# Reordering the row jobs of a feed-forward loop, with six load buffers, moved stores and a moved search step, in a one-layer decoder step

## The chip, the cores and the metric

The kernel runs on one core of a Trainium2 chip. The metric is the device time of one launch in microseconds (us), the median over runs. Engines are named as in the profile: PE is TensorE, DVE is VectorE, ACT is ScalarE, POOL is GpSimd and SP is SyncE.

## What is computed

One inference step of a decoder layer on 1024 prompt tokens and 8 x 8 sample tokens (1088 tokens in all), model width 1024, in float32: a half-step feed-forward block, a token mixer (sparse attention and a gated delta rule side by side), and a second half-step feed-forward block, each with a residual and a layer norm.

```python
def swiglu(x, w_gate, w_up, w_down):
    return (jax.nn.silu(x @ w_gate) * (x @ w_up)) @ w_down

def ffn_half_step(x, w_gate, w_up, w_down, g, b):
    return layer_norm(DEEP_ALPHA * x + 0.5 * swiglu(x, w_gate, w_up, w_down), g, b)

def reference(...):
    xp = ffn_half_step(xp, ffn1_w_gate[l], ffn1_w_up[l], ffn1_w_down[l], ln1_g[l], ln1_b[l])
    q, k, v, qi, ki, wi, qkv, z, b_g, a_g = mix_projection(xp, w_in[l], pos_p)
    att = dsa_prompt(q, k, v, qi, ki, wi)          # indexer scores, top 256 keys, attention over these
    gdn, s_new, c_new = gdn_branch(qkv, z, b_g, a_g, ...)   # conv, chunked gated delta rule, gate silu(z)
    xp = mixer_residual(xp, att, gdn, w_o[l], ln2_g[l], ln2_b[l])
    ...
    xp = ffn_half_step(xp, ffn2_w_gate[l], ffn2_w_up[l], ffn2_w_down[l], ln3_g[l], ln3_b[l])
```

The sample tokens (xs) go through the same steps, over a paged cache of 4096 keys.

D_FF is 2816: 22 blocks of 128 rows of w_down.

## The kernel before

One program runs stage after stage: first feed-forward block (about 30 to 809 us, with part one up to 564), projection (816 to 1256), sample delta rule, indexer of the samples (`index_sample`, to 1413), `delta_prompt`, `attend_prompt`, `attend_sample`, mixer output, second feed-forward block (2139 to 2924, with part one up to 2649). Matmuls in float32 are done as three products of a high and a low part, so every operand is split by ACT (high) and DVE (low).

**`ffn_two`** is both feed-forward blocks (`first` is true in the first). *Part one* has 22 phases; even phases make a gate block pair, odd phases an up block pair. A phase is seven products (a Strassen scheme on 2 x 2 blocks), each of 24 matmuls at L480, on the PSUM banks 0, 1, 2, 0, 1, 2, 3. ACT copies the first product out (first_p, L693), which sets bank 0 free for the fourth product; DVE adds the second to it (sum_v, L989), which sets bank 1 free for the fifth; third_p is L705; DVE's further sums are L1000 to L1025. After an even phase ACT computes the Silu of the gate (L736); after an odd phase DVE multiplies (L1035) and forms the pieces of h, which SP stores as seven transfers to scratch_h in the following even phase. L1000 of an even phase waits until they have landed.

Beside the phases run *row jobs*, in a list by `row_jobs` (L136). A "w" job takes a block of w_down: POOL loads it in two transfers into `raw_h` (L426), ACT sums its rows (L666, two instructions), DVE forms four differences of it (`form_w`, L913 to L918), and POOL stores these (L422) to scratch_w, for part two. An "o" job (first block only) takes a block of w_o: POOL loads it (L431; one transfer of 512 KB, or two of 256 KB for the first four), ACT sums its rows (L660), and nothing else follows. All jobs share one buffer. POOL loads job b once job b-1 has been summed and, if that was a w, formed and its store issued. `row_jobs` also deals the jobs out: the first job of a phase is summed by ACT in the middle of that phase (behind L705 and a high part) and formed by DVE ahead of L1025; the second is summed at the end of the phase ahead of the Silu and formed at the start of the next phase, ahead of sum_v. The first block has o0 to o7, then w0 to w21, two jobs in phases 0 to 8 and one in each of 9 to 20; the second has one w in each phase, two in phase 20. Phase 21 has none. The loads of x blocks (L440) hang on the first job of phases 4 to 11. In phase 21 the row sums are scaled to means (`row_meant`) and joined by DVE (`join_means`) ahead of L989.

*Part two* is 88 down units. Its operand is h, loaded back by POOL (`split_load`, L406) into buffers given by `split_slot`, split by ACT (L679) and DVE (L958), multiplied at L508. The first eight loads use two buffers by turns, later ones four others. SP loads the weights (`down_rows`, L332), four units ahead, ACT splits them (L621, L635). In the second block the results are turned by PE (L519, L527), normalised, and stored as rows; SP issues the five stores of the second token half between its weight loads, each after a wait for `rows_made` (L381, L385), and those of the first half at the end (L392), after POOL has shifted two of them (L456).

**`project`** runs 28 blocks of matmuls (L93), and beside them the prompt's key search, bit by bit: a bit is a compare on DVE (L2806) and ACT (L2851), and an update (L2856 to L2858, L2838). `SEARCH_BITS` (L1252) says how many bits go with which block. POOL stores the blocks of q, qkv and z (L1396); ACT copies z out as L1504, behind the bits of its block. At the end POOL waits for all these stores.

**`index_sample`** ends on DVE with the start of the sample search (pad, `begin`, the multiplication by the sign, pad; L2750 to L2753). **`delta_prompt`** begins on DVE with tables (L2136, L2239 to L2243) and then waits for `totals`; POOL clears two tiles meanwhile (L1900). **`attend_prompt`** loads z back on POOL.

Of the kernel before, what the change touches and what calls it, by code (L numbers as in the profile page):

```python
# [25 lines left out]
KT = D // P  # L26
# [109 lines left out]
def row_jobs(first):  # L136

    jobs = [("o", k) for k in range(KT)] if first else []
    jobs += [("w", b) for b in range(FB)]
    phases, at = [], 0  # L140
    for q in range(PHASES - 1):
        n = 2 if first and q < 9 else 1
        phases.append(list(range(at, min(at + n, len(jobs)))))
        at += n
    phases[-1] = list(range(phases[-1][0], len(jobs)))
    phases.append([])
    return jobs, phases
# [42 lines left out]
def split_slot(e):  # L190

    return e % 2 if e < AHEAD else 2 + e % 4
# [12 lines left out]
def ffn_two(nc, name, w_gate, w_up, w_down, res, homes, raws, ident, ones_mean, h_d, x_d, ws_d, fresh=None, store=None,  # L205
# [3 lines left out]
    with ExitStack() as ctx:  # L209
# [22 lines left out]
        raw_of += [plain[:, spare + a * TOKS:spare + (a + 1) * TOKS] for a in range(4)]  # L232
        x_parts = [plain[:, spare + (4 + 4 * a) * TOKS:spare + (8 + 4 * a) * TOKS] for a in range(2)]
# [75 lines left out]
        def _(sp):  # L309
# [58 lines left out]
            for n in range(DOWN_UNITS):  # L368
# [8 lines left out]
                if n - 2 in turn_at:  # L377
                    u = turn_at[n - 2]
                    t0, w = HALF_TILES[1][u]
                    sp.wait_ge(s["rows_made"], u + 1)  # L380
                    sp.dma_start(out_rows(t0, w), row_of(1, u)[0:w, :]).then_inc(s["rows_out"], 16)  # L381
            if not first:
                sp.wait_ge(s["rows_made"], 5)
                t0, w = HALF_TILES[1][4]
                sp.dma_start(out_rows(t0, w), row_of(1, 4)[0:w, :]).then_inc(s["rows_out"], 16)  # L385
# [7 lines left out]
                sp.wait_ge(s["rows_out"], 16 * 10)  # L393

        @block.gpsimd
        def _(pool):
            def split_load(e):
                i, c = divmod(SPLIT_ORDER[e], PAIRS)
                before = [d for d in range(e) if split_slot(d) == split_slot(e)]
                if before:  # L400
                    pool.wait_ge(s["split"], before[-1] + 1)
                if e == AHEAD:
# [13 lines left out]
            for b, (kind, row) in enumerate(jobs):  # L416
# [15 lines left out]
                if b in stream_at:  # L432
# [7 lines left out]
                    pool.dma_start(total if k == 0 else streamed, x_d[k]).then_inc(s["x_in"], 16)  # L440
            pool.wait_ge(s["w_formed"], 4 * FB)
            pool.wait_ge(s["row_summed"], len(jobs))
            pool.dma_start(ws_d[:, PAIRS - 1, :, 256:512].rearrange("f p c -> p f c"), w_forms).then_inc(s["w_stored"], 16)
            for e in range(7 * PAIRS):
# [7 lines left out]
            else:  # L452
                for n, u in enumerate((1, 3)):
# [148 lines left out]
        def _(act):  # L602
# [79 lines left out]
            def phase(q):  # L682
                if q >= 1:
# [10 lines left out]
                if q == PHASES - 1:  # L694
                    act.wait_ge(s["row_summed"], len(jobs))
# [13 lines left out]
                if jobs_of[q]:  # L709
                    row_sum(jobs_of[q][0])  # L710
# [21 lines left out]
                for b in jobs_of[q][1:]:  # L732
# [113 lines left out]
        def _(dve):  # L846
# [120 lines left out]
            def phase(q):  # L967
# [10 lines left out]
                if q == PHASES - 1:  # L978
# [3070 lines left out]
```

## Time and profile before

| what | us |
|---|---|
| median of 3 runs | 2921.61 |
| lowest and highest run | 2918.32, 2927.92 |
| the profiled execution's own time | 2926.03 |
| its span | 2924.3 |
| PE busy in it | 2618.6 (90%) |
| DVE busy | 1968.5 (67%) |
| ACT busy | 1199.8 (41%) |
| POOL busy | 408.6 (14%) |

A row of a timeline gives start, duration, engine, line, operation, tiles and shape, the number of like instructions run together (x2), and in brackets the time that the engine was idle before it and who ended that. A row of the waits gives the total, the number of times and the longest. L numbers are lines of the kernel before.

### The profile page before, as it was taken

What the parts mean: (1) busy time and instruction counts of PE and PEld (TensorE: products, weight loads), DVE (VectorE), ACT (ScalarE), POOL (GpSimd) and SP (SyncE); (2) the same over time, 40 slices, a digit from 0 to 9 for tenths busy, and PEclk for the clock granted to TensorE, in tenths of its full rate; (3) what the DMA queues carried; (4) which work ended last, traced back from release to release, by engine and by line L of the source; (5) the groups of instructions that cost most, each with busy time, mean ns of one, the idle gap of its engine ahead of it and who ended that gap; (6) DMA issues with size and microseconds to landing.
All of it is one profiled execution on the core that took longest, in us unless ns stands there. A gap on an engine that the chain in (4) does not pass through costs nothing. (4 is left out here: it accounts for less than half of the span.)

```text
span 2924.3 us, 50073 instructions
## 1 busy us (share of the span) xinstructions
PE 2618.6 (90%) x18865; PEld 2389.2 (82%) x18865; DVE 1968.5 (67%) x3421; ACT 1199.8 (41%) x2204; POOL 408.6 (14%) x687
## 2 busy tenths in 40 slices
PE   5987999999989999968798788798959999998997
PEld 5987999999988799943588655466959999998997
DVE  6666777756665678847777668554577787776565
ACT  3423333344433457712354544353143333334444
POOL 0011111121100000006000000374001111012110
PEclk8998999999989999958899999899969999999999
DMA  5444534576431122225111110487123544447663
GB/s 182 133 165 156 174 120 161 171 233 208 114 117 40 50 72 70 90 75 131 44 30 33 30 45 23 134 239 223 30 83 128 186 164 159 132 155 237 179 199 107
DMA packets 288900, 367.11 MB, mean 126 GB/s; under 512 B 64479, under 2 KB 208559, under 8 KB 288662
## 3 DMA queue, kind: packets, MB, share of 16 engines
q1 hardware_dynamic: 209206, 195.84, 21.5%
q0 software_dynamic: 48768, 156.82, 16.7%
q10 hardware_dynamic: 30688, 11.27, 1.5%
q8 instruction: 151, 2.47, 0.3%
q14 instruction: 87, 0.71, 0.1%
HBM read 262.75 MB, written 101.07 MB: 124 GB/s over the span
## 5 line engine op out<-in xcount | busy, mean ns | idle before, releaser
L480 PE MATMUL ffn_ps<-home_form_hi,ffn_w_hi 128*128 128x272 f32 x2464 | 523.1, 294 | 90.5 <-DVE home_form_lo L943 45.4
L480 PE MATMUL ffn_ps<-home_form_hi,ffn_w_lo 128*128 128x272 f32 x2464 | 518.6, 293 | 0.0
L480 PE MATMUL ffn_ps<-home_form_lo,ffn_w_hi 128*128 128x272 f32 x2464 | 517.1, 292 | 0.0
L480 PEld LDWEIGHTS ffn_ps<-home_form_hi,ffn_w_hi 128*128 128x128 f32 x2464 | 397.6, 193 | 95.4 <-issue 93.7
L508 PE MATMUL ffn_ps<-home_splits,ffn_w_hi 128*128 128x272 f32 x2464 | 416.1, 291 | 9.8 <-DVE second_res L1025 3.8
L480 PEld LDWEIGHTS ffn_ps<-home_form_lo,ffn_w_hi 128*128 128x128 f32 x2464 | 397.1, 193 | 0.0
L480 PEld LDWEIGHTS ffn_ps<-home_form_hi,ffn_w_lo 128*128 128x128 f32 x2464 | 393.4, 193 | 0.0
L508 PEld LDWEIGHTS ffn_ps<-home_splits,ffn_w_hi 128*128 128x128 f32 x2464 | 351.4, 190 | 13.8 <-DVE second_res L1025 4.0
L508 PE MATMUL ffn_ps<-home_splits,ffn_w_lo 128*128 128x272 f32 x1232 | 255.9, 289 | 0.0
L508 PEld LDWEIGHTS ffn_ps<-home_splits,ffn_w_lo 128*128 128x128 f32 x1232 | 194.0, 189 | 0.0
L621 ACT ACTIVATE ffn_w_hi<-ffn_w_lo_plain 128x512 fp32r<-128x512 f32 x88 | 55.3, 629 | 236.5 <-DVE ffn_w_lo_plain L866 175.8
L884 DVE TENSOR_TENSOR ffn_w_lo<-ffn_w_lo_plain,ffn_w_hi 128x512 fp32r<-128x512 f32 x88 | 60.9, 693 | 105.6 <-ACT ffn_w_hi L621 105.6
L406 POOL DMA_DIRECT2D home_plain<-scratch_h x138 | 74.1, 537 | 311.4 <-DVE home_splits L958 300.8
L2851 ACT ACTIVATE first_res<-main_scores_p,main_top_cand 128x768 bf16<-128x768 f32 (+2 forms) x96 | 99.0, 1034 | 33.5 <-DVE main_top_cand L2838 33.5
L958 DVE TENSOR_TENSOR home_splits<-home_plain,home_splits 128x544 fp32r<-128x544 f32 x138 | 99.2, 719 | 0.5
L93 PE MATMUL proj_ps_a<-first_x_hi,proj_w_hi 128*128 128x364 f32 x336 | 80.8, 350 | 14.4 <-DVE proj_w_lo L1642 14.0
L679 ACT ACTIVATE home_splits<-home_plain 128x544 fp32r<-128x544 f32 x138 | 88.8, 644 | 0.6 <-DMA home_plain<-scratch_h 0.6
L666 ACT ACTIVATE ffn_raw_h<-ffn_raw_h 128x512 f32<-128x512 f32 x88 | 54.3, 620 | 78.3 <-DMA ffn_raw_h<-in_ffn_w_down 78.3
L93 PEld LDWEIGHTS proj_ps_a<-first_x_hi,proj_w_hi 128*128 128x128 f32 x336 | 58.9, 197 | 26.9 <-issue 18.2
L426 POOL DMA_DIRECT2D ffn_raw_h<-in_ffn_w_down x88 | 62.7, 714 | 125.1 <-POOLq L4014 110.9
L93 PE MATMUL proj_ps_b<-first_x_hi,proj_w_hi 128*128 128x364 f32 x336 | 78.0, 340 | 1.7 <-DVE proj_w_lo L1642 1.7
L621 ACT ACTIVATE ffn_w_hi<-ffn_w_two 128x512 fp32r<-128x512 f32 x44 | 27.7, 630 | 121.3 <-DVE ffn_w_two L860 121.3
(709 smaller groups left out, 5468.3 us busy)
## 6 DMA issues: line engine op xcount, KB each, us to landing
home_plain<-scratch_h POOLq DMA_DIRECT2D x138, 272.0 KB, 3.3
ffn_raw_h<-in_ffn_w_down POOLq DMA_DIRECT2D x88, 256.0 KB, 4.5
scratch_h<-first_res SPq DMA_DIRECT2D x55, 272.0 KB, 3.2
scratch_h<-second_res SPq DMA_DIRECT2D x55, 272.0 KB, 3.1
scratch_h<-home_plain SPq DMA_DIRECT2D x44, 272.0 KB, 3.3
first_ffn_raw_g<-in_ffn_w_gate SPq DMA_DIRECT2D x11, 1024.0 KB, 5.6
first_ffn_raw_u<-in_ffn_w_up SPq DMA_DIRECT2D x11, 1024.0 KB, 5.6
scratch_w<-first_res POOLq DMA_DIRECT2D x22, 512.0 KB, 3.4
```

The lines of the kernel that those rows point to most:

```text
L93: last = pe.matmul(out[:, s, 0:USED[s]], w(k), x(k)[:, s * SL:s * SL + USED[s]], start=start and n == 0 and p == 0, stop=stop and n == len ...
L406: pool.dma_start(raw_of[split_slot(e)], h_d[i, c]).then_inc(s[f"h_in{split_slot(e)}"], 16)
L426: pool.dma_start(chunk[:, j], w_down[0, bass.ts(row // 2 * 2 + j, P), :].rearrange("p (i c) -> p i c", i=2)[:, :, (row % 2) * 256:(row % 2 ...
L480: last = pe.matmul(ps[:, 2 * b + a, 0:QT], w[:, n % RING, k * P:(k + 1) * P], forms[i][x][:, k, a * QT:(a + 1) * QT], start=k == 0 and p = ...
L508: last = pe.matmul(ps[:, 2 * m + a, 0:QT], w[:, unit % RING, at * P:(at + 1) * P], splits[:, h, x, a * QT:(a + 1) * QT], start=c == 0 and ...
L621: act.activation(four(w_hi[:, n % RING, :]), src, ACT.Copy).then_inc(whi_done, 1)
L666: ins = act.activation(part, part, ACT.Identity, accum_out=row_part[:, k % 2, at:at + 1])
L679: act.activation(splits[:, g % (2 * PAIRS), 0, :], raw_of[split_slot(e)], ACT.Copy).then_inc(s["split_high"], 1)
L884: dve.tensor_tensor(four(w_lo[:, n % RING, :]), src, four(w_hi[:, n % RING, :]).bitcast(F32), ALU.subtract).then_inc(wlo_done, 1)
L958: dve.tensor_tensor(splits[:, h, 1, :], raw_of[split_slot(e)], splits[:, h, 0, :].bitcast(F32), ALU.subtract).then_inc(s["split"], 1)
L2851: act.activation(self.part(dump, i), self.score(i), ACT.Sign, bias=self.candidate(i), accum_out=self.count[:, i:i + 1]).then_inc(act_count ...
```

## The change

- `row_jobs`: the list of the first block becomes w0, o0, w1, o1, ..., w7, o7, w8, ..., w21. Two jobs (one w, one o) in phases 0 to 7, one in 8 to 20, and w21 in phase 21, in both blocks. In phase 21 ACT sums w21 right behind L693 and DVE forms it ahead of `join_means`.
- `split_slot`: the first eight loads of part two use six buffers (6, 7, 0, 1, 8, 9, 6, 7), four of them new and in place of the x streams and the w forms. The first two loads are issued ahead of the waits for the last form and the last w store; the fifth waits until all w stores have landed.
- The five row stores of the second half move from SP to POOL, behind all of POOL's split loads, with a semaphore of their own.
- `SEARCH_BITS`: one bit fewer with block 27 (the last), one more with block 16.
- The last two z stores of the projection are no longer waited for at its end; POOL waits for them in `attend_prompt`.
- The start of the sample search moves from the end of `index_sample` to `delta_prompt`, behind L2243 and ahead of the wait for `totals`.

```diff
 def row_jobs(first):
-    jobs = [("o", k) for k in range(KT)] if first else []
-    jobs += [("w", b) for b in range(FB)]
+    jobs = []
+    for b in range(FB):
+        jobs.append(("w", b))
+        if first and b < KT:
+            jobs.append(("o", b))
     phases, at = [], 0
     for q in range(PHASES - 1):
-        n = 2 if first and q < 9 else 1
+        n = 2 if first and q < KT else 1
         phases.append(list(range(at, min(at + n, len(jobs)))))
         at += n
-    phases[-1] = list(range(phases[-1][0], len(jobs)))
-    phases.append([])
+    phases.append(list(range(at, len(jobs))))
     return jobs, phases
...
 def split_slot(e):
-    return e % 2 if e < AHEAD else 2 + e % 4
+    return (6, 7, 0, 1, 8, 9, 6, 7)[e] if e < AHEAD else 2 + e % 4
...
+        raw_of += [flat[:, at:at + TOKS] for at in (6912, 6912 + TOKS, 4368, 4368 + TOKS)]
...
-                if n - 2 in turn_at:
-                    u = turn_at[n - 2]
-                    t0, w = HALF_TILES[1][u]
-                    sp.wait_ge(s["rows_made"], u + 1)
-                    sp.dma_start(out_rows(t0, w), row_of(1, u)[0:w, :]).then_inc(s["rows_out"], 16)
             if not first:
-                sp.wait_ge(s["rows_made"], 5)
-                t0, w = HALF_TILES[1][4]
-                sp.dma_start(out_rows(t0, w), row_of(1, 4)[0:w, :]).then_inc(s["rows_out"], 16)
...
-                sp.wait_ge(s["rows_out"], 16 * 10)
+                sp.wait_ge(s["rows_out"], 16 * 5)
+                sp.wait_ge(s["second_rows_out"], 16 * 5)
...
             def split_load(e):
...
+                if e == 4:
+                    pool.wait_ge(s["w_stored"], 16 * FB)
...
+            pool.wait_ge(s["residual_summed"], KT - 1)
+            split_load(0)
+            split_load(1)
             pool.wait_ge(s["w_formed"], 4 * FB)
             pool.wait_ge(s["row_summed"], len(jobs))
             pool.dma_start(ws_d[:, PAIRS - 1, :, 256:512].rearrange("f p c -> p f c"), w_forms).then_inc(s["w_stored"], 16)
-            for e in range(7 * PAIRS):
+            for e in range(2, 7 * PAIRS):
                 split_load(e)
...
             else:
+                for u in range(5):
+                    t0, w = HALF_TILES[1][u]
+                    pool.wait_ge(s["rows_made"], u + 1)
+                    pool.dma_start(out_rows(t0, w), row_of(1, u)[0:w, :]).then_inc(s["second_rows_out"], 16)
...
                 act.activation(pieces(first_p), two(0), ACT.Copy).then_inc(copied, 1)
                 if q == PHASES - 1:
+                    for b in jobs_of[q]:
+                        row_sum(b)
...
                 if q == PHASES - 1:
+                    for b in jobs_of[q]:
+                        form_w(b)
                     join_means()
...
-SEARCH_BITS = {14: 2, 15: 2, 16: 1, 17: 2, 18: 2, 19: 2, 20: 4, 21: 1, 22: 2, 23: 2, 24: 3, 25: 3, 26: 3, 27: 3}
+SEARCH_BITS = {14: 2, 15: 2, 16: 2, 17: 2, 18: 2, 19: 2, 20: 4, 21: 1, 22: 2, 23: 2, 24: 3, 25: 3, 26: 3, 27: 2}
...
-                pool.dma_start(dst, stage[:, i % 2, 0:NT]).then_inc(s[f"stored{i % 2}"], 16)
-            pool.wait_ge(s["stored0"], 16 * ((len(staged) + 1) // 2))
-            pool.wait_ge(s["stored1"], 16 * (len(staged) // 2))
+                pool.dma_start(dst, stage[:, i % 2, 0:NT]).then_inc(
+                    z_stored if i >= len(staged) - 2 else s[f"stored{i % 2}"], 16)
...
             own(dve.tensor_scalar(odd_rows[:, 1:LEVELS - 1], odd_rows[:, 1:LEVELS - 1], -1.0, None, ALU.mult))
+            top.pad(dve, own)
+            top.begin(dve, own, dump, s["sign_made"])
+            own(dve.tensor_scalar(top.scores[:, :], top.scores[:, :], top.sign[:, 0:1], None, ALU.mult))
+            top.pad(dve, own)
             dve.wait_ge(s["totals"], 1)
...
-            top.pad(dve, own)
-            top.begin(dve, own, dump, s["sign_made"])
-            own(dve.tensor_scalar(scores[:, :], scores[:, :], top.sign[:, 0:1], None, ALU.mult))
-            top.pad(dve, own)
...
+            pool.wait_ge(z_stored, 32)
```

## Rows read from the trace of the kernel before

**Rows 1.** Stage table: stretch, its us, PE, PEld, DVE, ACT, POOL busy, PEclk, DMA.

```profile
162.00:330.00 168.00, 135.87 (x969) 134.08 (x969) 106.45 (x172) 49.71 (x101) 27.36 (x39) 0.90 0.49 162
330.00:560.00 230.00, 229.33 (x1824) 228.82 (x1824) 172.02 (x264) 84.55 (x152) 25.38 (x36) 1.00 0.45 146
2630.00:2660.00 30.00, 20.18 (x149) 19.36 (x148) 15.20 (x27) 13.21 (x22) 6.75 (x13) 0.92 0.43 135
2660.00:2870.00 210.00, 210.00 (x1640) 208.60 (x1640) 132.82 (x186) 94.91 (x158) 38.36 (x70) 1.00 0.67 207
```

**Rows 2.** Waits from 162 to 330 us: total us, times, longest us.

```profile
PE ffn_ps L480 <- ACT first_res L693: 28.7, 6, 6.1
PE ffn_ps L480 <- DVE first_res L989: 3.4, 3, 2.0
```

**Rows 3.** Timeline of POOL and ACT around one stall, 162 to 172 us.

```profile
162.36 0.76 POOL L422 DMA_DIRECT2D scratch_w<-first_res  x1 [20.93 <-DVE first_res L918]
...
168.29 0.63 ACT L666 ACTIVATE ffn_raw_h<-ffn_raw_h 128x512 f32<-128x512 f32 x1 [4.60 <-DMA ffn_raw_h<-in_ffn_w_down]
...
169.53 2.00 ACT L736 ACTIVATE first_res<-first_res 128x2176 f32<-128x2176 f32 x1
171.44 0.60 ACT L693 ACTIVATE first_res<-ffn_ps 128x544 f32<-128x544 f32 x1
```

**Rows 4.** Timelines of ACT, PE and POOL, second block, around phases 19 and 20.

```profile
2596.36 0.63 ACT L621 ACTIVATE ffn_w_hi<-ffn_w_two 128x512 fp32r<-128x512 f32 x1 [2.73 <-DVE ffn_w_two L860]
...
2603.09 0.41 PE L480 MATMUL ffn_ps<-home_form_hi,ffn_w_hi 128*128 128x272 f32 x2
...
2603.68 0.77 POOL L422 DMA_DIRECT2D scratch_w<-second_res  x1 [18.86 <-DVE second_res L918]
```

**Rows 5.** The w_o loads (KB each, median us to landing) and sums, 60 to 140 us.

```profile
ffn_raw_h<-in_w_o POOLq DMA_DIRECT2D x4, 512.0 KB, 4.6
...
L660 ACT ACTIVATE ffn_raw_h<-ffn_raw_h 128x1024 f32<-128x1024 f32 x8 | 8.4, 1046 | 0.0
```

**Rows 6.** Waits of DVE from 73 to 162 us.

```profile
DVE first_res L1000 <- DMA scratch_h<-first_res: 6.1, 2, 5.0
DVE first_res L1025 <- PE ffn_ps L480: 5.6, 4, 1.6
```

**Rows 7.** PE at the first block's seam (timeline), and its waits from 2600 us on.

```profile
568.26 0.77 PE L508 MATMUL ffn_ps<-home_splits,ffn_w_hi 128*128 128x272 f32 x4 [1.49 <-DVE first_res L1025]
...
PE ffn_ps L527 <- DVE home_plain L1175: 4.1, 2, 3.8
PE ffn_ps L508 <- DVE second_res L1025: 3.8, 1, 3.8
...
PE ffn_ps L508 <- DVE second_res L1015: 2.4, 1, 2.4
```

**Rows 8.** Waits of ACT from 2880 us on, and POOL's last work (timeline).

```profile
ACT ffn_w_hi L635 <- DMA second_ffn_raw_g<-in_ffn_w_down: 9.0, 2, 5.2
...
2911.83 4.65 POOL L456 TENSOR_TENSOR home_plain<-home_plain 128x1024 f32<-128x1024 f32 x2 [52.08 <-ACT home_plain L842]
```

**Rows 9.** Timelines of DVE, POOL and PE in the projection and behind its end.

```profile
1101.13 0.17 DVE L1654 COPY proj_saved<-proj_xin 128x3 f32<-128x3 f32 x1 [6.11 <-ACT proj_xin L1508]
...
1244.87 0.17 DVE L2856 TENSOR_TENSOR main_top_hit<-main_top_count,main_top_limit 128x6 int32<-128x6 f32 x1 [1.20 <-ACT first_res L2851]
...
1248.96 0.17 DVE L2856 TENSOR_TENSOR main_top_hit<-main_top_count,main_top_limit 128x6 int32<-128x6 f32 x1 [1.20 <-ACT first_res L2851]
...
1250.11 0.53 POOL L1396 DMA_DIRECT2D scratch_z<-first_res  x1 [12.09 <-ACT first_res L1504]
1257.01 0.55 POOL L2351 DMA_DIRECT2D sample_later_big<-table_later_big  x1 [6.36 <-POOLq L3929]
...
1261.49 0.85 PE L2359 MATMUL sdelta_wide<-main_ident,sdelta_cur 128*64 128x128 f32 x3 [16.92 <-DMA sample_member<-table_member]
```

**Rows 10.** Timeline of DVE at the start of the prompt's delta rule.

```profile
1417.71 2.78 DVE L2243 TENSOR_SCALAR delta_odd_rows<-delta_odd_rows 128x5 f32<-128x5 f32 x1
```

More of the change, by code:

```diff
@@ L682, in phase @@
             def phase(q):
+                own_jobs = jobs_of[q] if q < PHASES - 1 else []
                 if q >= 1:
@@ L708, in phase @@
                 high(q + 1, 0)
-                if jobs_of[q]:
-                    row_sum(jobs_of[q][0])
+                if own_jobs:
+                    row_sum(own_jobs[0])
                 if q == PHASES - 1:
@@ L731, in phase @@
                     split_high(7)
-                for b in jobs_of[q][1:]:
+                for b in own_jobs[1:]:
                     row_sum(b)
@@ L1017, in phase @@
                 low(q + 1, 3)
-                if jobs_of[q]:
+                if jobs_of[q] and q < PHASES - 1:
                     form_w(jobs_of[q][0])
@@ L1285, in project @@
             k_out, v_out, ki_out, conv_out, q_out, z_out, qkv_out, res, rstd, gb, raw_first, resid_out,
-            buffers):
+            buffers, z_stored):
     plan = projection_plan()
@@ L2956, in attend_prompt @@
 def attend_prompt(nc, ident, ident_bf, causal_bf, q, k_t, v_tok, top_s, bias_p, bias_s, mix_hi, mix_lo,
-                  norm_w, q_in, z_in, o_in, roots):
+                  norm_w, q_in, z_in, o_in, roots, z_stored):
     order = [1] + list(reversed(range(2, TILES - 1))) + [0]
@@ L3920, in decoder_step @@
                     r = Scope(nc, keep, "main", side="right")
+                    z_stored = r.sem("z_stored")
                     k_t, ki_t = r.sb("k_t", [P, TP]), r.sb("ki_t", [P, TP])
@@ L3940, in decoder_step @@
                                  out["conv_sample"].rearrange("l b r c -> (l b r) c")), q_d, z_d, qkv_d, res, rstd,
-                                gb1, proj_first, res_d, proj_bufs)
+                                gb1, proj_first, res_d, proj_bufs, z_stored)
             with ExitStack() as c2:
@@ L3996, in decoder_step @@
                         attend_prompt(nc, ident[:, :], ident_bf[:, :], later_bf[:, :], q, k_t, v_tok, top_s,
-                                      bias_p, bias_s, mix_hi, mix_lo, a["gdn_norm_w"], q_d, z_d, o_d, squares)
+                                      bias_p, bias_s, mix_hi, mix_lo, a["gdn_norm_w"], q_d, z_d, o_d, squares,
+                                      z_stored)
+                        nc.clear_and_free_semaphores([z_stored])
                 rows = Scope(nc, ctx, "second").sb("rows", [P, 2, D])
```

## Prediction

> **What bounds the kernel now.** I read the stage table first [rows 1], then the waits of the slow stage [rows 2], then one of its stalls row by row [rows 3]. TensorE sets the pace: from 330 to 560 us it is busy 229.33 of 230 us and runs 1824 matmuls, 0.1257 us each. From 162 to 330 us, in the same loop, it runs 969, which at that pace take 121.8 us; they took 168, so 46.2 us are lost. 32.1 of these are idle time (168 less 135.87), the other 14.1 a clock granted at 0.90 on the mean instead of 1.00, part of the time at the lower of its two levels after such idle stretches. Of the idle time 28.7 us are six waits for the copy at L693, ScalarE's evacuation of a phase's first product, and 3.4 are waits for L989 [rows 2].
>
> The stall [rows 3]: there is one row buffer, so the second w job of a phase can load only after VectorE has formed the first (L918). GpSimd issues the store of that form at 162.36 and then the loads, ScalarE reaches the row sum L666 at 168.29, then the Silu L736 (2.00 us), and only at 171.44 the copy L693. TensorE's fourth product, which reuses the bank, has waited up to 6.1 us [rows 2]. The form of that second w falls at the start of the next phase, delays VectorE there and with it the next load: phases of two w's hand their lateness on.
>
> **1. Row jobs, first FFN.** The eight w_o jobs ("o", no work on VectorE) are spread over phases 0 to 7 beside one w each, the other w's take phases 8 to 21. So in no phase does a second form or a second w load occur. What is to be priced is an o load at the end of phases 0 to 7, in the place of a w load at the end of phases 4 to 8. An undisturbed phase with one w is in [rows 4]: the next phase starts at T = 2603.09, the L422 store is issued at T+0.59 and takes 0.77, so an o load goes out at T+1.36 (or, in two halves, the second at some T+1.9). It lands 4.6 us later and takes 1.05 us to sum, 0.2 more to read out [rows 5]: done at T+7.2 to T+7.7. At odd phase ends the copy L693 (0.60) follows at once and ends by T+8.3, ahead of the fourth product at T+9.05 (three products of 24 matmuls of 0.1257 us): no stall. At even ends the Silu comes between: T+9.8 to T+10.3, a gap of 0.8 to 1.3 us, four times: 4 us.
>
> The next w load leaves at T+7.3 to T+8.1 and, its second half 0.7 later, lands by the same 4.6 us at T+12.6 to T+13.4. Its row sum may start up to some T+13 without harm: in the undisturbed phase, which began 21.1 us (168 matmuls) before T, ScalarE had 2.73 us without work up to 2596.36 [rows 4], that is up to 14.4 us into the phase, and the sum takes 1.24. So it is just in time, unless the transfer meets the h stores of even phases. For that the nearest row is L1000's wait for those stores, twice, 1.1 and 5.0 us [rows 6]; VectorE has at least 1.6 us of slack in a phase (L1025's longest wait for TensorE). Three even phases late by 3.1 less 1.6: 4.5 us, bounds 0 and 3 x 3.4 = 10. The clock adds 14.1/32.1 = 0.44 us per us of gap: 4 us. What stays in any case is L989's 3.4 us. Left over: 4 + 4.5 + 4 + 3.4 = 16; gain 30, less 2 for phase 0, where a w now runs beside the turning of the input, for which no row shows a price: **28 us, bounds 16 and 40** (every late transfer at 5.0 and the even ends longer by a microsecond, or none late).
>
> **2. Seam of parts one and two, second FFN.** Phase 20 has two w's, again with a load at its end. From 2630 to 2660 us TensorE runs 149 matmuls, which at the pace behind it (210/1640 = 0.128 us) take 19.1 us: 10.9 lost [rows 1], of which L508's waits for L1015 and L1025 are 2.4 and 3.8 [rows 7]; the rest is the late load at phase 20's end and the clock (0.92). After: w21 is alone in phase 21. Its row sum (1.24 us) sits behind first_p's copy and its form (1.6 us, four operations) ahead of join_means, both on the chain to sum_v: at most 2.8, taken at 1.6 since the fourth and fifth products hide part. The first loads of part two no longer queue behind the last w store, and six buffers let six of them be under way where two alternated with VectorE's L958. Some 0.5 us of L508's waits stays. **Gain 9 us, bounds 6 and 11.** In the first FFN phase 21 had no job, and L508 waits once, 1.49 us, for L1025 [rows 7]; the buffers may save that, the added sum and form cost about as much: **0, from -2 to +1**.
>
> **3. Row stores on GpSimd.** SP's loads of the last units stand behind waits for finished rows. ScalarE's L635 waits 9.0 us for two such loads [rows 8] and TensorE's L527 4.1 us in turn [rows 7]; products in its queue cover the rest. The clock at the rate above adds 1.8. **Gain 5, bounds 3 and 6.** The five stores cost GpSimd five issues; it has 52.08 us without work before its next instruction, L456 at 2911.83 [rows 8], which needs rows of the other half, so they hide there. If the last came late it would push L456 by an issue, 0.5 us. The Trainium skill (DMA: Bandwidth & Descriptors, Issuing engine by pattern) speaks against this move: plain stores belong to the sync engine, whose path starts faster than GpSimd's. By it each of the five would land some tenths of a microsecond later; no row of this part shows it, and the sum would be the same, as the stores of the other half, which stay on SP, end last.
>
> **4. End of the projection.** One search bit takes 4.09 us (from L2856 to L2856), and the last z store leaves at 1250.11, only behind the last bit, though TensorE ended at 1244.57 (its 16.92 us of idle time end at 1261.49) [rows 9]. One bit fewer in the last block brings the store 4.1 us forward. Not waiting for its landing can give from 0 (the queue's drain at the block's end takes as long) to some 5: GpSimd was idle 6.36 us between that issue and its first instruction of the next stage, the landing and the start of the stage among it. **Gain 5, bounds 3 and 9.** The bit goes to block 16, where VectorE sits idle for 6.11 us in one stretch [rows 9], more than the 4.09: hidden; without that cover it costs 4. The wait on z_stored in attend_prompt comes hundreds of microseconds after the issue: nothing.
>
> **5. Sample sign from index_sample to delta_prompt.** The work moves over one block boundary, and VectorE is last on both sides: index_sample ends with it, and in delta_prompt the step before the totals, L2243, takes 2.78 us for 128x5 elements, held up by something else [rows 10]. The moved work stands behind L2243, so it does not fill that time. **0, from -1 to +1.**
>
> **Sum.** 28 + 9 + 0 + 5 + 5 + 0 = 47 us. The profiled execution took 2926.0 us (span 2924.3), 4.4 above the median of the runs, 2921.6; the gains are the same at either. 2926.0 - 47 = 2879 for a profile like that one, 2921.6 - 47 = **2875 us** for the median.
>
> **Rivals.** *The late w load meets the h stores in every even phase* (16 in 100). Against: of the two even phases seen, one lost 1.1 us. For: now the w load regularly follows an o load, so it leaves at T+7 to T+8, amid seven stores, as in the phase that lost 5.0. Four phases at 5.0 and four Silu ends of 1.4, 26 us, with the clock's 0.44 37, and the 3.4: 40 left over instead of 16. The first FFN gains 6 less 2, the total 23: 2898. The Trainium skill (DMA: Bandwidth & Descriptors, Queues, rings and completion order) has each DMA engine alternate between the queues that hold work, so a load and a store in flight together would each take about twice as long while they overlap; by that rule this rival is the rule in even phases. The 5.0 us of [rows 6] agree with it, the 1.1 do not.
>
> *The second FFN's seam keeps its loss* (8 in 100): the first loads of part two wait for h stores of the last phase rather than for buffers. For: L508's releasers are L1015 and L1025, VectorE's sums amid split work, not loads. Then 47 - 9 = 38: 2884.
>
> *Slower: the o loads stall the phase ends as the second w loads do now* (7 in 100). Place: L693 behind L660 in phases 0 to 7; price as measured now, (28.7 + 14.1)/6 = 7.1 us each, 57 us, and L1000's 5.0 with the clock in four phases, 29: 86 in place of 46, a loss of 40, of which parts 2 to 4 return 19: 2943. It decides from the point where an o row sum ends more than some 4 us behind T+9; against it speaks that o rows have no form and land 4.6 us after the issue. With the w loads on time only the 57 remain: 11 lost, 19 won, 2914, within the bound.
>
> **How the numbers follow.** Forecast 69 in 100, its own range 2860 to 2889; rivals 16, 8 and 7. About 0.3% (8.8 us) is what a measurement here can tell from no change. The range of 2857 to 2899 takes in the forecast, the first two rivals and most of the bounds: part 1 at 40 and the rest as taken is 2863, with parts 2 and 4 at their upper ends too 2857; part 1 at 16 is 2887, with all other parts at their low ends 2897. Faster than 2912.8: 0.92 (forecast and two rivals, less a little for unlucky sums); within 0.3%: 0.04; slower: 0.04.
>
> **What would show it.** Right: from 162 to 330 us TensorE busy above 155 us at a clock above 0.96, waits of L480 for L693 below 8 us over all phases; o row sums at the ends of phases 0 to 7; L508's waits near 2650 us under 2 us; no DMA wait of L635 above 2 us near 2890; about 11 us of idle time in place of TensorE's 16.92. Wrong: waits of L480 for L693 after every phase (third rival), L1000 waiting for DMA several us in each even phase (first), or a new idle stretch of TensorE in phase 0 or 21.

## The result, and the profile after

The changed kernel takes 2872.78 us (median of 4 runs, 2866.61 to 2878.94) against 2921.74 us before: a ratio of 0.983, 95% interval 0.9801 to 0.986, 49 us. The profiled executions took 2926.03 and 2878.94 us, 47.1 apart; the sum had said 47 (2879 for the profile, 2875 for the median). Stage by stage, from the two traces (a stage's ends are the same instructions in both):

| stage | before, us | after, us | gain | forecast |
|---|---|---|---|---|
| first block, last sum of phase 0 to last sum of phase 10 | 257.3 | 232.2 | 25.1 | 28 |
| first block, last sum of phase 20 to the statistics | 235.5 | 234.9 | 0.6 | 0 |
| projection, to the sample delta rule | 445.0 | 439.8 | 5.2 | 5 |
| index_sample and delta_prompt | 356.1 | 355.7 | 0.5 | 0 |
| second block, last sum of phase 20 to the statistics | 247.1 | 236.7 | 10.4 | 9 |
| second block, statistics to the end | 52.3 | 46.7 | 5.6 | 5 |

The remaining stretches (start, gap ahead of the projection, sample attention, mixer output, start of the second block) differ by -3.9 to +3.4 us and cancel to 0.3. Of these the change touches only the start, since w0 now runs in phase 0: the last sum of phase 0 comes at 71.1 us after the change and came at 73.0 before.

The stage table of the changed kernel (stretch, its us, PE, PEld, DVE, ACT, POOL busy, PEclk, DMA):

```profile
73.00:162.00 89.00, 81.25 (x611) 80.86 (x610) 55.78 (x85) 32.13 (x58) 12.32 (x19) 0.92 0.50 155
162.00:330.00 168.00, 161.73 (x1272) 160.80 (x1271) 126.58 (x192) 61.23 (x112) 23.52 (x35) 0.99 0.52 172
330.00:560.00 230.00, 228.43 (x1814) 227.74 (x1814) 175.37 (x270) 88.98 (x161) 30.11 (x46) 1.00 0.50 167
2590.00:2620.00 30.00, 28.38 (x226) 28.20 (x225) 21.99 (x39) 15.15 (x25) 9.37 (x16) 1.00 0.55 178
```

Against [rows 1]: from 162 to 330 us PE now runs 1272 matmuls where it ran 969, at a clock of 0.99 instead of 0.90. Part of the loss has moved forward, into the phases in which a w and an o job now meet: from 73 to 162 us PE runs 611 matmuls at 0.92, where the trace before shows

```profile
73.00:162.00 89.00, 89.00 (x713) 89.00 (x712) 59.64 (x87) 34.61 (x57) 6.20 (x11) 1.00 0.43 140
```

That is 303 more in one stretch and 102 fewer in the other, 201 in all, at 0.1257 us each the 25 us of the table. The 30 us around the second seam hold 226 matmuls where they held 149.

Its waits, PE and DVE, 65 to 345 us (L485, L699, L999 and L1010 are L480, L693, L989 and L1000 of before), and PE from 2590 us on (L513 and L524 were L508 and L519):

```profile
PE ffn_ps L485 <- ACT first_res L699: 12.0, 4, 4.8
PE ffn_ps L485 <- DVE first_res L999: 2.7, 4, 0.7
...
DVE first_res L1010 <- DMA scratch_h<-first_res: 8.4, 4, 3.7
...
PE ffn_ps L485 <- DVE second_res L999: 1.6, 1, 1.6
PE ffn_ps L513 <- ACT ffn_var L788: 1.1, 1, 1.1
PE ffn_ps L524 <- DVE home_plain L1092: 0.2, 1, 0.2
```

The six waits for the first copy, 28.7 us [rows 2], are four of 12.0 us. L1010 waits for the h stores in four even phases, 8.4 us. At the second seam the waits of the down units for phase 21's sums, 2.4 and 3.8 us [rows 7], are gone; the sums of w21 cost the 1.6 us at L999.

One of the four waits that are left, at the end of phase 2 (timelines of POOL, ACT and PE):

```profile
106.48 1.48 POOL L424 DMA_DIRECT2D ffn_raw_h<-in_ffn_w_down  x2 [6.23 <-ACT ffn_raw_h L665]
122.94 0.77 POOL L420 DMA_DIRECT2D scratch_w<-first_res  x1 [14.98 <-DVE first_res L926]
123.71 1.08 POOL L429 DMA_DIRECT2D ffn_raw_h<-in_w_o  x2
...
113.44 0.63 ACT L671 ACTIVATE ffn_raw_h<-ffn_raw_h 128x512 f32<-128x512 f32 x1 [4.51 <-DMA ffn_raw_h<-in_ffn_w_down]
...
129.25 1.06 ACT L665 ACTIVATE ffn_raw_h<-ffn_raw_h 128x1024 f32<-128x1024 f32 x1 [4.97 <-DMA ffn_raw_h<-in_w_o]
...
130.30 2.00 ACT L744 ACTIVATE first_res<-first_res 128x2176 f32<-128x2176 f32 x1
132.21 0.60 ACT L699 ACTIVATE first_res<-ffn_ps 128x544 f32<-128x544 f32 x1
...
132.96 0.79 PE L485 MATMUL ffn_ps<-home_form_hi,ffn_w_hi 128*128 128x272 f32 x2 [4.83 <-ACT first_res L699]
```

The reader is to see the chain of before [rows 3] in a milder form. The w load of phase 2 went out at 106.48 and its row sum began at 113.44, 7.0 us later and 15.4 us into the phase (which began at 98.0: PE's wait starts at 128.13, less 9.05, less 21.05). The form came late with it, so the store that frees the buffer was issued at T+3.9 (T = 119.1) and not at T+0.6; the o load followed, and ACT sat 4.97 us idle in front of the o sum while Silu and copy stood behind it. That w load shared the DMA engines with the h stores of an even phase. The issues, KB each and median us to landing, from 100 to 112 us (phase 2) and from 125 to 137 us (phase 3, no h stores):

```profile
scratch_h<-first_res SPq DMA_DIRECT2D x5, 272.0 KB, 3.6
ffn_raw_h<-in_ffn_w_down POOLq DMA_DIRECT2D x2, 256.0 KB, 5.9
```

```profile
ffn_raw_h<-in_ffn_w_down POOLq DMA_DIRECT2D x2, 256.0 KB, 3.1
```

It is so in each pair of phases: the second transfer of the w load landed 5.4 to 6.5 us after its issue in phases 2, 4, 6 and 8, and 3.2 to 3.8 us in phases 1, 3, 5 and 7.

The ends of projection and kernel, and the start of delta_prompt (timelines of PE, POOL and DVE):

```profile
1229.81 1.49 PE L2372 MATMUL sdelta_wide<-main_ident,sdelta_cur 128*64 128x128 f32 x6 [11.67 <-DMA sample_member<-table_member]
...
1219.55 0.53 POOL L1406 DMA_DIRECT2D scratch_z<-first_res  x1 [7.96 <-ACT first_res L1513]
1225.02 0.55 POOL L2364 DMA_DIRECT2D sample_later_big<-table_later_big  x1 [4.94 <-POOLq L3940]
...
1381.27 2.78 DVE L2252 TENSOR_SCALAR delta_odd_rows<-delta_odd_rows 128x5 f32<-128x5 f32 x1
...
1390.28 1.12 PE L1926 MATMUL delta_bank_x<-main_ident,delta_cur 128*128 128x128 f32 x4 [8.34 <-DVE delta_sums L2259]
...
2857.34 0.55 POOL L457 DMA_DIRECT2D out_y_sample<-home_plain  x1 [2.84 <-DVE home_plain L1185]
2864.31 4.64 POOL L461 TENSOR_TENSOR home_plain<-home_plain 128x1024 f32<-128x1024 f32 x2 [6.42 <-ACT home_plain L850]
```

PE's gap ahead of the sample delta rule is 11.67 us in place of 16.92 [rows 9]. GpSimd issues the last of the moved row stores at 2857.34 and is idle for 6.42 us before L461, so they hide. L2252 still takes its 2.78 us [rows 10].

### The profile page after: what moved, and what is told of

It reads as the page before. It is cut to its first block and busy times, and to the rows that moved or that the text cites. A ratio compares the mean times of both kernels' runs of the same rounds, so it can differ in the third digit from the quotient of the medians.

```text
span 2877.3 us, 50055 instructions
## 1 busy us (share of the span) xinstructions
PE 2605.5 (91%) x18850; PEld 2380.9 (83%) x18865; DVE 1968.9 (68%) x3421; ACT 1201.7 (42%) x2204; POOL 411.7 (14%) x692
## 5 line engine op out<-in xcount | busy, mean ns | idle before, releaser
L485 PE MATMUL ffn_ps<-home_form_hi,ffn_w_hi 128*128 128x272 f32 x2464 | 520.0, 293 | 70.0 <-DVE home_form_lo L951 46.0
L485 PE MATMUL ffn_ps<-home_form_hi,ffn_w_lo 128*128 128x272 f32 x2464 | 516.5, 291 | 0.0
L485 PE MATMUL ffn_ps<-home_form_lo,ffn_w_hi 128*128 128x272 f32 x2464 | 515.2, 291 | 0.0
L485 PEld LDWEIGHTS ffn_ps<-home_form_hi,ffn_w_hi 128*128 128x128 f32 x2464 | 394.8, 192 | 74.3 <-issue 73.7
L513 PE MATMUL ffn_ps<-home_splits,ffn_w_hi 128*128 128x272 f32 x2464 | 413.6, 290 | 2.1 <-ACT ffn_var L788 2.1
L485 PEld LDWEIGHTS ffn_ps<-home_form_lo,ffn_w_hi 128*128 128x128 f32 x2464 | 394.5, 192 | 0.0
L485 PEld LDWEIGHTS ffn_ps<-home_form_hi,ffn_w_lo 128*128 128x128 f32 x2464 | 391.7, 192 | 0.0
L513 PEld LDWEIGHTS ffn_ps<-home_splits,ffn_w_hi 128*128 128x128 f32 x2464 | 349.5, 189 | 5.4 <-issue 3.6
L513 PE MATMUL ffn_ps<-home_splits,ffn_w_lo 128*128 128x272 f32 x1232 | 254.9, 288 | 0.0
L513 PEld LDWEIGHTS ffn_ps<-home_splits,ffn_w_lo 128*128 128x128 f32 x1232 | 192.7, 188 | 0.0
L93 PE MATMUL proj_ps_a<-first_x_lo,proj_w_hi 128*128 128x364 f32 x336 | 76.7, 338 | 0.0
```

The costliest lines, as they stand in the source:

```text
L93: last = pe.matmul(out[:, s, 0:USED[s]], w(k), x(k)[:, s * SL:s * SL + USED[s]], start=start and n == 0 and p == 0, stop=stop and n == len ...
L485: last = pe.matmul(ps[:, 2 * b + a, 0:QT], w[:, n % RING, k * P:(k + 1) * P], forms[i][x][:, k, a * QT:(a + 1) * QT], start=k == 0 and p = ...
L513: last = pe.matmul(ps[:, 2 * m + a, 0:QT], w[:, unit % RING, at * P:(at + 1) * P], splits[:, h, x, a * QT:(a + 1) * QT], start=c == 0 and ...
```

## The experiments

Many stages that an edit doesn't touch agree between traces to some tenths of a microsecond: the last stage is 46.73 to 46.76 us in all but the two with SP's row stores, phases 11 to 20 of the first block take 213.2 to 213.9, the first block's seam 234.9 to 235.7 in the eight traces with the jobs and loads of the change. So most experiments are read from the stage that they touch and not from the total. The runs of the changed kernel span 12.3 us, and eight of the experiments ran once: u_jobs2 (2868.13 us) and u_rows (2870.91) lie below the changed kernel's median although their own stages became longer. The others that ran once took 2883.31 (u_slots), 2885.33 (u_nohoist), 2877.9 (u_four), 2877.16 (u_zwait), 2865.71 (v_z_sp) and 2874.36 us (v_sign_late).

Some stages differ though nothing in them was edited: phases 1 to 8 of the first block (183.7 to 191.0 us with the dealing of the change), the projection (last section), `index_sample` (84.5 to 87.9 in the kernels that follow from the changed one), the stretch from `attend_prompt` to phase 0 of the second block (514.8 to 521.6), and the second block's seam (below).

**u_jobs1: the first block's row jobs as before.** The old list and phases for `first`, with the rest of the change:

```diff
 def row_jobs(first):
+    if first:
+        jobs = [("o", k) for k in range(KT)] + [("w", b) for b in range(FB)]
+        ...
+            n = 2 if q < 9 else 1
```

> The changed kernel with the first block's row jobs dealt as before (o jobs first, two w's per phase in 4 to 8, none in 21); all else as changed. Theory (the stalls of the second w's load were the loss): part one of the first block gets its six waits for the first product's copy back, 28 us of them, and the run is 25 us above the changed kernel, near 2898. Rival (the lateness between 60 and 330 us comes from what w loads and h stores share, whatever the dealing): under 10 us above it.

Measured: 2894.15 us, ratio to before 0.9917 (0.9899 to 0.9935), 21 above the changed kernel by medians. The two were timed at different times, each beside the kernel before; by the differences to it (26.0 and 49.0 us) it is 23. The same stage took 256.4 us, 24.1 more than in the trace after. Its waits of PE, and the stage table:

```profile
PE ffn_ps L495 <- ACT first_res L709: 27.7, 6, 5.4
...
162.00:330.00 168.00, 136.75 (x977) 134.87 (x976) 106.25 (x172) 49.71 (x101) 27.06 (x40) 0.90 0.49 162
```

The six waits and the clock of 0.90 are back: the dealing alone carries part 1. The rival falls. At the first block's seam the old dealing, beside the new buffers, is 1.9 us shorter (233.0 for 234.9): that is what w21 in phase 21 costs there.

**u_jobs2: w20 and w21 both in phase 20 of the second block.**

```diff
+    if not first:
+        phases[-2] += phases[-1]
+        phases[-1] = []
```

> The changed kernel with w20 and w21 both in phase 20 of the second block, as before. Theory (the seam's 10 us are half the late load at phase 20's end, half the wait for buffers): 4 to 6 us are lost between 2590 and 2620 us, a wait of about 2.5 us for the first product's copy at the start of phase 21 comes back, and the waits of the first down units stay away. Rival 1 (all of it was the late w): 9 to 11 us lost. Rival 2 (all of it was the buffers): under 1.5.

**u_slots: two buffers, no early loads. u_nohoist: six buffers, no early loads. u_four: early loads, but four buffers.**

```diff
-    return (6, 7, 0, 1, 8, 9, 6, 7)[e] if e < AHEAD else 2 + e % 4
+    return e % 2 if e < AHEAD else 2 + e % 4 # u_slots
+    return (6, 7, 0, 1, 0, 1, 0, 1)[e] if e < AHEAD else 2 + e % 4 # u_four
...
-            pool.wait_ge(s["residual_summed"], KT - 1) # u_slots, u_nohoist
-            split_load(0)
-            split_load(1)
...
-            for e in range(2, 7 * PAIRS):
+            for e in range(7 * PAIRS):
```

The comments behind # name the runs and are not in the code; all lines below the first cut belong to u_slots and u_nohoist.

> The changed kernel with two buffers for the first eight loads of part two, none issued ahead of the last w store, in both blocks. Theory (half the second block's seam is the buffers): 4 to 6 us lost there, with waits of the first down units for the sums of phase 21, and 1 to 2 us at the first block's seam. Rival (the late w alone): under 1 us at either seam.

> The changed kernel with all six buffers, but with the first two loads of part two issued only behind the last form and the last w store. Taking buffers and early issue away together had cost 8.2 and 9.9 us at the starts of part two (second and first block). Theory (early issue: the last w store now leaves in phase 21, and loads behind it come too late for VectorE's split work in that phase): most of it, 5 to 8 us each, is lost here too. Rival (the number of buffers): under 2 us.

> The changed kernel with the first two loads of part two issued early into their two buffers, but with only two more buffers by turns for the next six. Theory (early issue): under 3 us lost at the start of part two in either block. Rival (the number of buffers): 5 to 8 us in each.

Measured, last sum of phase 20 to the statistics, in us:

| kernel | second block | more than after | first block | more than after |
|---|---|---|---|---|
| before | 247.1 | 10.4 | 235.5 | 0.6 |
| after | 236.7 | | 234.9 | |
| u_jobs2 | 238.9 | 2.1 | not touched | |
| u_slots | 244.4 | 7.6 | 244.8 | 9.9 |
| u_nohoist | 241.4 | 4.7 | 241.8 | 6.9 |
| u_four | 238.7 | 2.0 | 239.2 | 4.3 |

Waits of PE at the second seam in u_jobs2, then in u_slots, in u_nohoist and in u_four:

```profile
PE ffn_ps L488 <- ACT second_res L702: 2.2, 1, 2.2
PE ffn_ps L488 <- DVE second_res L1002: 1.2, 1, 1.2
```

```profile
PE ffn_ps L510 <- DVE second_res L1032: 4.1, 1, 4.1
PE ffn_ps L510 <- DVE second_res L1022: 2.1, 1, 2.1
PE ffn_ps L482 <- DVE second_res L996: 1.1, 1, 1.1
```

```profile
PE ffn_ps L510 <- DVE second_res L1022: 1.6, 1, 1.6
PE ffn_ps L510 <- DVE second_res L1032: 1.6, 1, 1.6
PE ffn_ps L482 <- DVE second_res L996: 0.8, 1, 0.8
```

```profile
PE ffn_ps L485 <- DVE second_res L999: 2.0, 1, 2.0
PE ffn_ps L513 <- DVE second_res L1035: 1.6, 1, 1.6
```

The second block's stage varies by itself. In the seven other traces whose second seam is that of the changed kernel it took 236.7 to 236.9 us (four of them) and 238.4 to 238.8 (u_jobs1, v_late_o and v_z_sp). Those three wait 1.8 to 2.2 us for the first sum (sum_v, L999 in the changed kernel), and the granted clock is 0.83 in the ten us that hold the wait; the others wait 1.4 to 1.7 us, at a clock of 1.00. So 2 us of total prove nothing here. In u_jobs2 and u_four the clock is 1.00 throughout and the waits are 3.4 and 3.6 us where the trace after has 1.6: their 2 us are idle time of TensorE. Of the 7.6 us of u_slots 5.7 are waits (7.3 for 1.6), of the 4.7 of u_nohoist 2.4 (4.0 for 1.6); the rest goes with the clock, 0.80 and 0.83 in the ten us behind the last sum of phase 21.

Putting w21 back beside w20 loses 2.1 of the 10.4 us, net of what w21 costs in phase 21; the theory of halves was too high for it, and neither rival holds alone. For u_slots the theory said 4 to 6 us in the second block, and 7.6 came. For u_nohoist the theory of early issue said 5 to 8 us each; 4.7 and 6.9 came (the 8.2 in that expectation is the 7.6 of the table). Buffers and early loads together are worth 7.6, of which the early issue alone brings back 5.6 (u_four loses 2.0) and the buffers alone 2.9 (u_nohoist loses 4.7). In the first block the expectation for u_slots missed by far: 9.9 us and not 1 to 2. There the w job in phase 21 sets the last store late, and it takes the early loads and the buffers to keep that from costing (6.9 us without the one, 4.3 without the other); without both the changed kernel would be 9.3 us behind the kernel before at that seam (244.8 for 235.5). For u_four the theory held in the second block and not in the first (4.3 for under 3).

**u_rows: the row stores back on SP.**

```diff
+                if n - 2 in turn_at:
+                    sp.wait_ge(s["rows_made"], u + 1)
+                    sp.dma_start(out_rows(t0, w), row_of(1, u)[0:w, :]).then_inc(s["second_rows_out"], 16)
...
-                    pool.wait_ge(s["rows_made"], u + 1)
-                    pool.dma_start(out_rows(t0, w), row_of(1, u)[0:w, :]).then_inc(s["second_rows_out"], 16)
```

> The changed kernel with the five row stores of the second half issued by SP between its weight loads, as before. Theory: the DMA waits of the weight splits near the end come back (9 us over two) and the last 50 us get 4 to 6 us longer. Rival (the loads would have been in time, the waits were the transfers' own length): no difference above 1 us.

Measured: the last stage is 52.63 us for 46.74, 5.9 more, and ACT waits again for the weight loads as in [rows 8]:

```profile
ACT ffn_w_hi L644 <- DMA second_ffn_raw_g<-in_ffn_w_down: 9.3, 2, 5.5
```

The theory holds. The changed kernel has no such row.

**u_zwait and v_z_sp: the end of the projection.** u_zwait waits again for the last two z stores; v_z_sp lets SP issue the last of them, on a semaphore of its own.

```diff
+            pool.wait_ge(z_stored, 32) # u_zwait, end of POOL's program
...
-            for i, n in enumerate(staged): # v_z_sp
+            for i, n in enumerate(staged[:-1]):
...
+            sp.wait_ge(s["evacuated"], n + 1)
+            sp.dma_start(z_out[plan[n][1]], stage[:, i % 2, 0:NT]).then_inc(z_stored[1], 16)
```

> The changed kernel with GpSimd waiting again for the landing of the last two z stores at the end of the projection; the search bits stay moved. Theory (the bit brought 4.1 us, not waiting brought the rest): TensorE's gap ahead of the sample delta rule is 12.5 to 13 us in place of 11.7. Rival (the wait was most of the 5 us): 15 us or more.

> The changed kernel with the last z store of the projection issued by SP instead of GpSimd. Theory (what is left between the last z store and the next stage is the drain of GpSimd's own DMA queue, 4.16 us, which waits for the landing though no instruction asks for it): TensorE's gap ahead of the sample delta rule falls from 11.7 to about 8 us. Rival (any engine's queue is drained for as long): no change above 0.5 us.

The first product of the next stage, with PE's gap ahead of it, in u_zwait and in v_z_sp:

```profile
1226.05 1.25 PE L2373 MATMUL sdelta_wide<-main_ident,sdelta_cur 128*64 128x128 f32 x5 [13.05 <-DMA sdelta_cur<-scratch_qkv]
```

```profile
1220.83 1.49 PE L2375 MATMUL sdelta_wide<-main_ident,sdelta_cur 128*64 128x128 f32 x6 [7.76 <-DMA sample_member<-table_member]
```

Of the 5.25 us (16.92 to 11.67) the bit brought 3.9 and the missing wait 1.4; the gap is 11.3 to 12.1 us in the nine traces whose projection ends as in the changed kernel, so 1.4 stands for 1.0 to 1.8. With SP as issuer another 3.9 us go. The drains at the block's end, with their length in ns and start in us, of GpSimd in the trace after and of SP in v_z_sp:

```profile
L1307 POOLq DRAIN  x1: 4165/4165/4165, 1219.5 to 1219.5; - x1
```

```profile
L1307 SPq DRAIN  x1: 113/113/113, 1214.7 to 1214.7; - x1
```

In the trace after, GpSimd's drain lasts to 1223.69, past the landing of its store at 1222.51, and the next stage's first load goes out behind it, at 1224.54. In v_z_sp that load goes out at 1215.63, ahead of the landing of SP's store at 1216.97. The expectations held (13.05 against 12.5 to 13, 7.76 against 8).

**v_sign_late: the start of the sample search further down.** The four lines move from behind L2252 to behind the first two chunks' inputs, ahead of the first search bit.

> The changed kernel with the start of the sample search moved further down delta_prompt, behind the first two chunks' inputs. Theory (the 5.9 us stand on the chain to the totals and so only changed sides of the block boundary): the first turn of delta_prompt comes 5.9 us earlier after its start, and the whole of delta_prompt is 3 to 6 us shorter. Rival (VectorE is the limit of that stretch anyway): the first turn comes earlier but the stage is as long as in the changed kernel, within 1 us.

```profile
1373.76 0.38 PE L2014 MATMUL delta_bank_t<-main_gate,gdn_tab 128*128 128x32 f32 x2 [1.93 <-PEq L3992]
...
1380.16 1.12 PE L1926 MATMUL delta_bank_x<-main_ident,delta_cur 128*128 128x128 f32 x4 [2.69 <-DVE delta_sums L2255]
```

The first turn comes 6.40 us after the stage's start, in place of 12.32, and the rest of the stage takes 260.9 us for 256.6 (256.1 to 257.2 in the traces that leave it as it is): 1.6 of the 5.9 us stay, and 2.0 in v_all below. The theory's 3 to 6 missed, and the rival's 1 is nearer: most of the moved work costs as much behind the first turn.

**v_late_o: the o row sum behind the copy.**

```diff
                 act.activation(pieces(first_p), two(0), ACT.Copy).then_inc(copied, 1)
+                for b in jobs_of[q - 1][1:] if q else ():
+                    row_sum(b)
...
-                for b in own_jobs[1:]:
-                    row_sum(b)
```

> The changed kernel with the row sum of an o job moved on ScalarE from the end of its phase (ahead of the Silu and of the copy of the next phase's first product) to behind that copy. Theory (the 9 to 12 us of waits that are left at the ends of phases 0, 2, 4 and 6 are the landing of the o load in front of Silu and copy): those waits go, with their clock 11 to 15 us, and the run is near 2858. Rival (they are the lateness of VectorE and of the w loads, which follow the o load and now leave about 1 us later): the time comes back as waits for other sums and the run is within 4 us of the changed kernel.

Measured: 2859.75 us, ratio to before 0.9785 (0.9765 to 0.9806), 13 below the changed kernel by medians and 11 by the differences to the kernel before (59.8 and 49.0); phases 1 to 8 take 175.7 us where nine traces with the dealing of the change and the other order have 183.7 to 191.0. Its waits of PE and its stage table:

```profile
PE ffn_ps L485 <- DVE first_res L999: 5.5, 7, 1.2
...
73.00:162.00 89.00, 87.77 (x701) 87.59 (x700) 64.07 (x101) 35.53 (x63) 14.29 (x22) 1.00 0.53 169
```

No wait for the first copy is left, and the clock is 1.00 from 73 us on; of the 12.0 us of waits 2.8 come back at L999 (5.5 for 2.7). The w loads of phases 2, 4, 6 and 8 land as late as before (the second transfer after 5.3 to 6.3 us). So the order on ScalarE made TensorE wait for late loads, and the theory holds.

**v_all: v_late_o, v_z_sp and v_sign_late together.**

> The changed kernel with three of the edits tried together: the o row sum behind the copy, the last z store by SP, the start of the sample search further down. They touch different stages, so the sum is expected: 13 (the o row sum, by medians) + 4 (z store) + 1.6 (search) = 18 to 19 us below the changed kernel, near 2854. If they shared a wait, under 15.

Measured: 2853.98 us (5 runs, 2849.76 to 2858.89), ratio to before 0.978 (0.9765 to 0.9796): 18.8 below the changed kernel by medians, as the sum said, but 14.7 by the differences to the kernel before (63.7 and 49.0), where under 15 was to show a shared wait. The stages speak for the sum: the last sum of phase 0 to that of phase 10 takes 216.4 us for 229.7 on the mean of the nine traces with the change's dealing and order, the gap ahead of the sample delta rule 7.85 for 11.67, `delta_prompt` 267.0 for 268.9, together 19 us. It beats both kernels by total; its lead over v_late_o alone lies inside the two intervals and rests on the stage lengths.

## Why the prediction came out

The time lay 2 us from the forecast, and of the six parts none missed by more than 3 us. Not all of the working behind them was right.

- *Part 1, first block.* The mechanism holds (u_jobs1). The size was 25.1 in the traces compared, 25 to 32 over all traces with this dealing. Ten undisturbed phases (11 to 20) take 213.2 us, so 44.1 were lost in phases 1 to 10 before and 19.0 after, where the working had 46 and 16. The odd ends had no stall, as said. What failed is the price of the even ends, 4 us, with the lateness of VectorE beside it, 4.5: the four waits were 2.9, 4.8, 1.9 and 2.3 us, 12.0 together. Lateness and Silu are one chain. In phases 2, 4 and 6 the w load met the h stores and landed late, VectorE waited for the same stores (L1010), the form came late, and the store that lets the o load go left at T+3.9, T+1.6 and T+2.0 where T+0.59 was said: 3.3, 1.0 and 1.4 us, 5.7 in place of 4.5. With the 0.8 to 1.3 us of the working these are about the last three waits. At the end of phase 0 the store left at T+0.5, on time; there ScalarE loads a table ahead of the first Silu, 1.28 us that the working did not have:

```profile
79.02 1.28 ACT L744 ACT_TABLE_LOAD   x1
```

  The clue that waits for L693 would fall below 8 us was therefore missed. Busy time (161.73) and clock (0.99) from 162 to 330 us were as named, but part of the loss now lay ahead of that window (81.25 of 89 us at 0.92). The 2 us charged for phase 0 do not show: its last sum comes at 70.7 to 73.3 us in the eleven traces with the new dealing, at 73.0 in the two with the old.
- *The first rival* had its condition come true, in every even phase: the w load met the h stores. Its price did not: L1010's waits were 3.7, 1.3, 1.5 and 1.9 us, 8.4 where the rival had 20 and the forecast some 9. Nor did its conclusion, 40 us left over. The third rival fell: no stall at odd ends.
- *Part 2.* The size was right (10.4 for 9; 8.3 to 10.4 over the traces with this seam), and so was the 1.6 us for w21 in phase 21. The split was not worked out: buffers and early loads, taken together, are worth 7.6, the w job alone 2.1. At the first block's seam the 0 came out by luck (0.6). The working had a saving of at most 1.49 us there, and a cost of about as much; without buffers and early loads the first block would lose 9.3 us, and they save 9.9.
- *The second rival* named L508's waits for L1015 and L1025 as sums, not loads. The sums were late because split work on late loads stood ahead of them on VectorE. The loads' landing, a split behind them, and the sum L1025, in the trace before:

```profile
2644.79 0.66 ACT L679 ACTIVATE home_splits<-ffn_raw_h 128x544 fp32r<-128x544 f32 x1 [4.65 <-DMA ffn_raw_h<-scratch_h]
...
2656.77 0.73 DVE L958 TENSOR_TENSOR home_splits<-ffn_raw_h,home_splits 128x544 fp32r<-128x544 f32 x1 [0.81 <-ACT home_splits L679]
2657.41 0.71 DVE L1025 TENSOR_TENSOR second_res<-second_res,ffn_ps 128x544 f32<-128x544 f32 x1
```

  With early loads and six buffers the waits for these sums are gone; without early loads they are back (u_slots, u_nohoist), and with four buffers one of 1.6 us is left (u_four).
- *Part 3* held at 5.6, and 5.9 when undone. Where the Trainium skill (DMA: Bandwidth & Descriptors, Issuing engine by pattern) spoke against the move, the trace shows five issues of 0.53 to 0.55 us in idle time of GpSimd and no longer end.
- *Part 4* held: 3.9 for the bit (4.1 said) and 1.4 for the wait, between the bounds of 0 and 5.
- *Part 5* held (0.5), though these stages take 353.3 to 357.4 us in traces in which they are the same. The moved work still stands behind L2252, and v_sign_late shows that another place would bring little.

## What to carry to other kernels

Where jobs share one buffer, price a job by the whole loop that frees the buffer (work, store, issue, landing, first reader), and look at what stands behind that first reader in the order of its engine: a sum that only the next load was waiting for, queued ahead of a copy that TensorE needed, cost 11 to 13 us. A loss at a seam can be cancelled by a gain in the same edit, so take the parts away one by one before calling one of them free.

## What the runs showed that was not expected

In the projection the same block of matmuls takes 18.3 or 13.8 us, from one trace to the next, in stages that no edit touches. The window rows of the changed kernel and of u_jobs1 for it:

```profile
819.00:837.30 18.30, 18.26 (x96) 17.81 (x97) 7.55 (x8) 6.79 (x8) 2.89 (x4) 0.72 0.50 155
```

```profile
843.30:857.10 13.80, 13.80 (x96) 13.54 (x97) 7.50 (x8) 6.79 (x8) 2.89 (x4) 1.00 0.66 205
```

Both run 96 matmuls without a gap, behind the same gap of 1.79 us; the granted clock is 0.72 in one and 1.00 in the other. In the changed kernel it falls to the lower level behind the gap (0.50 from 821.97 to 825.97 us) and is back at 1.00 from 829.97 on; in u_jobs1 it does not fall at all. The kernel before, v_z_sp and v_all have the longer block as well, u_nohoist one in between, the other seven traces the short one, like u_jobs1. So the cost behind one and the same stall differs by 4.5 us between executions, and a gain of that size in a stage should be checked against the granted clock before it is given to an edit. One thing goes with it: an earlier stall, 6.1 us into the projection, lasts 0.36 to 0.40 us in the four traces with the long block and 0.54 to 1.33 us in the eight with the short one (1.64 in u_nohoist). Why the clock falls in some executions and not in others was not tried and stays open.
